# Eight-core hybrid conv/attention layer: four staging tiles for the convolution's output, respaced input pieces, and five kinds of stores moved to GpSimd's DMA queue

## The diff under test

The convolution's output gets four staging tiles, one per channel block, instead of two used alternately; block cb waits for the store of block cb of the chunk before. The four pieces of the `u4` load of a chunk (one for each tap offset, 540 KB read per piece) are issued behind K block 0 of chunk 2j + 2, K blocks 0 and 3 of chunk 2j + 3 and V block 1 of chunk 2j + 2, instead of behind the four K blocks of chunk 2j + 2. The stores of K, V (both forms), u, the convolution's output and the attention's output are issued by GpSimd, each at the same modelled time as before; the stores of Q, of the forget sums and of the halo stay on SyncE. Three start-up loads share one semaphore, and the waits on them are for all three.

```diff
--- before.py
+++ after.py
@@ -178,7 +178,7 @@
     m2 = B("m2", [128, CH], F32)
     lrs = B("lrs", [128, CH], F32)
     ust = [B(f"ust{i}", [128, CH], BF16) for i in range(2)]
-    cvst = [B(f"cvst{i}", [128, CH], BF16) for i in range(2)]
+    cvst = [B(f"cvst{i}", [128, CH], BF16) for i in range(4)]
     sq = B("sq", [128, 8, CH], BF16)
     th = [B(f"th{i}", [128, CH], F32) for i in range(2)]
     tmp = [B(f"tmp{i}", [128, CH], F32) for i in range(2)]
@@ -237,11 +237,11 @@
 
     d_x = [sem(f"d_x{g}") for g in range(8)]
     d_xp = [sem(f"d_xp{g}") for g in range(4)]
-    d_const, d_ident, d_xh, d_cwb, d_m32 = (sem("d_" + n) for n in ("const", "ident", "xh", "cwb", "m32"))
+    d_const, d_ident, d_halo = (sem("d_" + n) for n in ("const", "ident", "halo"))
     d_win = {n: sem("d_win" + n) for n in "kvqg"}
     d_kst, d_vst, d_qst, d_cst, d_ones, d_uh = (sem("d_" + n) for n in ("kst", "vst", "qst", "cst", "ones", "uh"))
     d_ust = [sem(f"d_ust{i}") for i in range(2)]
-    d_cvst = [sem(f"d_cvst{i}") for i in range(2)]
+    d_cvst = [sem(f"d_cvst{i}") for i in range(4)]
     d_u4 = [sem(f"d_u4_{i}") for i in range(4)]
     d_kr = [sem(f"d_kr{i}") for i in range(NKV)]
     d_vr = [sem(f"d_vr{i}") for i in range(NKV)]
@@ -866,7 +866,7 @@
         def halo():
             for k in range(8):
                 yield T["hsqgo"] + 1.2 * k
-                act.wait_ge(d_xh, 16)
+                act.wait_ge(d_halo, 48)
                 scalar.activation(out=sqh[:, k, :], in_=xh[:, k, :], func=AF.Square).then_inc(a_hsq, 1)
             yield T["hs",] + 0.3
             act.wait_ge(pe_hs, 1)
@@ -1114,11 +1114,11 @@
                     vector.tensor_tensor(out=A, in0=A, in1=lrs[:], op=ALU.mult).then_inc(v_A, 1)
 
                 def swish(cb, n):
-                    A, C, use = acc[:, cb, :], cvst[cb % 2], 2 * j + cb // 2
+                    A, C = acc[:, cb, :], cvst[cb]
                     dve.wait_ge(a_L, 4 * j + cb + 1)
                     vector.tensor_scalar(out=A, in0=A, scalar1=V(V_HG + cb), scalar2=V(V_HB + cb), op0=ALU.mult, op1=ALU.add).then_inc(v_A, 1)
                     dve.wait_ge(v_A, n + 1)
-                    dve.wait_ge(d_cvst[cb % 2], 16 * use)
+                    dve.wait_ge(d_cvst[cb], 16 * j)
                     vector.scalar_tensor_tensor(out=C[:], in0=m2[:], scalar=1.0, in1=A, op0=ALU.add, op1=ALU.mult).then_inc(v_C, 1)
 
                 yield ln_at(j, 0)
@@ -1299,9 +1299,9 @@
 
         def conv_weights():
             yield T["gate", 0, 3] + 2.0
-            pool.wait_ge(d_cwb, 16)
+            pool.wait_ge(d_halo, 48)
             n = chained(gpsimd.tensor_scalar(out=cwb[:], in0=cwb[:], scalar1=0.5, scalar2=None, op0=ALU.mult))
-            pool.wait_ge(d_m32, 16)
+            pool.wait_ge(d_halo, 48)
             for q in range(8):
                 yield T["gate", 0, 3] + 4.0 + 2.4 * q
                 pool.wait_ge(g_own, n)
@@ -1430,8 +1430,11 @@
                     if j in (0, LAST):
                         yield T["u4go", j] + 3.0 * s + 6.0
                     else:
-                        yield T["k", 2 * j + 2, s] + 0.5
-                        pool.wait_ge(pe_k, 4 * (2 * j + 2) + s + 1)
+                        c = 2 * j + 2
+                        at_, sem_, n = ((T["k", c, 0], pe_k, 4 * c + 1), (T["k", c + 1, 0], pe_k, 4 * c + 5), (T["k", c + 1, 3], pe_k, 4 * c + 8),
+                                        (T["v", c, 1], pe_v, 4 * c + 2))[s]
+                        yield at_ + 0.5
+                        pool.wait_ge(sem_, n)
                     pool.wait_ge(d_uh, 64)
                     for i in range(2):
                         pool.wait_ge(d_ust[i], 16 * (2 * j + 2))
@@ -1459,6 +1462,43 @@
                         pool.wait_ge(d_y[j % 2][g], 16 * (j // 2))
                     gpsimd.dma_start(out=x1[j % 2][:, 2 * g:2 * g + 2, :], in_=xT_d[2 * j + 1, :, 2 * g:2 * g + 2, :]).then_inc(d_x1[j % 2][g], 16)
 
+        def k_stores():
+            for j in range(NOWN):
+                yield T["k", 2 * j + 1, 3] + 3.0
+                pool.wait_ge(v_k, 8 * j + 8)
+                gpsimd.dma_start(out=k_s[j], in_=kst[:]).then_inc(d_kst, 16)
+
+        def v_stores():
+            for j in range(NOWN):
+                yield T["v", 2 * j + 1, 3] + 3.0
+                pool.wait_ge(v_v, 8 * j + 8)
+                pool.wait_ge(g_F, j + 1)
+                gpsimd.dma_start(out=v_s[j], in_=vst[:]).then_inc(d_vst, 16)
+                pool.wait_ge(v_raw, 4 * j + 4)
+                pool.wait_ge(v_set, 2)
+                gpsimd.dma_start(out=vd_s[j], in_=vraw[:]).then_inc(d_vraw, 16)
+
+        def u_stores():
+            for j in range(NOWN):
+                for cb in range(4):
+                    n = 4 * j + cb
+                    yield T["val", j, cb] + 2.0
+                    pool.wait_ge(v_u, n + 1)
+                    gpsimd.dma_start(out=u_s[j, cb * 128:(cb + 1) * 128, HALO:UW], in_=ust[n % 2][:]).then_inc(d_ust[n % 2], 16)
+
+        def conv_stores():
+            for j in range(NOWN):
+                for cb in range(4):
+                    yield ln_at(j, cb) + 5.5
+                    pool.wait_ge(v_C, 4 * j + cb + 1)
+                    gpsimd.dma_start(out=conv_s[cb * 128:(cb + 1) * 128, j * CH:(j + 1) * CH], in_=cvst[cb][:]).then_inc(d_cvst[cb], 16)
+
+        def attn_stores():
+            for j in range(NOWN):
+                yield T["tr", j, 3] + 1.5
+                pool.wait_ge(v_aT, 4 * j + 4)
+                gpsimd.dma_start(out=attn_s[:, j * CH:(j + 1) * CH].rearrange("(c p) t -> p c t", p=128), in_=aT[:]).then_inc(d_aT, 16)
+
         def ffn_weights():
             halves = [(o[i][:, n * a:n * a + n, :], w[i][:, n * a:n * a + n, :]) for i in range(NFG) for o, w, n in ((wg_b, wg_d, 4), (wu_b, wu_d, 4))
                       for a in range(2)]
@@ -1469,7 +1509,7 @@
                 gpsimd.dma_start(out=o, in_=w).then_inc(d_cast[n % 4], 16)
 
         interleave(setup(), causal(), forget(), conv_copies(), conv_weights(), mix_sums(), y_sums(), last_rows(), x_loads(), u_loads(),
-                   out_weights(), x1_loads(), ffn_weights())
+                   out_weights(), x1_loads(), k_stores(), v_stores(), u_stores(), conv_stores(), attn_stores(), ffn_weights())
 
 
     def sync_program(sync):
@@ -1493,25 +1533,9 @@
                     sync.dma_start(out=heads[:, 0, 1, :], in_=pt[0][0:64, 0:CH]).then_inc(d_ones, 16)
                     sync.dma_start(out=heads[:, 1:4, 0, :], in_=pt[0][0:64, 0:3 * CH].rearrange("p (r t) -> p r t", r=3)).then_inc(d_ones, 16)
             yield T["ss", 3] + 10.0
-            sync.dma_start(out=xh[:], in_=xh_d).then_inc(d_xh, 16)
-            sync.dma_start(out=cwb[:], in_=cw4_d).then_inc(d_cwb, 16)
-            sync.dma_start(out=m32[:], in_=m32_d).then_inc(d_m32, 16)
-
...
+            sync.dma_start(out=xh[:], in_=xh_d).then_inc(d_halo, 16)
+            sync.dma_start(out=cwb[:], in_=cw4_d).then_inc(d_halo, 16)
+            sync.dma_start(out=m32[:], in_=m32_d).then_inc(d_halo, 16)
 
         def q_stores():
             for j in range(NOWN):
@@ -1526,14 +1550,6 @@
                 for a in range(4):
                     row = c_s[j, :, 1 + a, 1, :] if a < 3 else c_s[j, :, 0, 0, :]
                     sync.dma_start(out=row.rearrange("h (b t) -> b h t", t=128), in_=cst[32 * a:32 * a + 32, :]).then_inc(d_cst, 16)
-
...
         def halo_stores():
             yield T["hval", 3] + 2.0
@@ -1541,19 +1557,6 @@
             for cb in range(4):
                 sync.dma_start(out=u_s[:, cb * 128:(cb + 1) * 128, 0:HALO].rearrange("j p t -> p j t"),
                                in_=uh[:, cb, :].rearrange("p (j t) -> p j t", j=NOWN)).then_inc(d_uh, 16)
-
...
         def k_loads():
             for j in range(NOWN):
@@ -1606,8 +1609,8 @@
         def mix_loads():
             for j in range(NOWN):
                 yield T["f_load", j] + 0.2
-                for i in range(2):
-                    sp.wait_ge(d_cvst[i], 16 * (2 * j + 2))
+                for i in range(4):
+                    sp.wait_ge(d_cvst[i], 16 * (j + 1))
                 sp.wait_ge(pe_a1, 8 * j)
                 sp.wait_ge(pe_g, 8 * LAST)
                 sync.dma_start(out=cv[:], in_=conv_s[:, j * CH:(j + 1) * CH].rearrange("(c p) t -> p c t", p=128)).then_inc(d_cv, 16)
@@ -1667,8 +1670,7 @@
 
         start = [max(T["c3", j], T["q", j, 3], T["k", 2 * j + 1, 3]) + 12.0 for j in range(NOWN)]
         unit_end = [steps_before(j, h) + 2 * u + 1 for j in range(NOWN) for h in range(NH) for u in range(j + 1)]
-        interleave(startup(), q_loads(), k_loads(), k_stores(), v_stores(), q_stores(), c_stores(), u_stores(), halo_stores(), conv_stores(),
-                   attn_stores(), mix_loads(), weight_loads(), y_stores())
+        interleave(startup(), q_loads(), k_loads(), q_stores(), c_stores(), halo_stores(), mix_loads(), weight_loads(), y_stores())
         for g in range(4):
             sp.wait_ge(d_y[0][g], 16 * (NOWN // 2))
```

## The computation

```python
BATCH, SEQ, D_MODEL = 4, 8192, 1024     # D_CONV = 512, 8 attention heads x 64, D_FF = 2816, conv width 31
h = rmsnorm(x, g_mix_pre[l])
a_val, a_gate, q, k, v, f_logit = jnp.split(h @ w_in[l], splits, axis=-1)
u = a_val * jax.nn.sigmoid(a_gate)                       # gated values
u = causal_depthwise_conv(u, conv_w[l], conv_b[l])       # width 31, per channel
conv_out = jax.nn.silu(layernorm(u, conv_ln_g[l], conv_ln_b[l]))
log_f = jax.nn.log_sigmoid(f_logit + b_forget[l])
attn = forgetting_attention(heads(q), heads(k), heads(v), log_f)   # causal, logits + sums of log_f
mix = jnp.concatenate([conv_out, attn_out], axis=-1) @ w_out[l]
x = x + rmsnorm(mix, g_mix_post[l])
h = rmsnorm(x, g_ffn_pre[l])
y = (jax.nn.silu(h @ w_gate[l]) * (h @ w_up[l])) @ w_down[l]
x = x + rmsnorm(y, g_ffn_post[l])
```

## The kernel as it stood

| | |
|---|---|
| time, 3 runs | 2545.17 us median (2537.01 to 2769.34) |
| profiled execution, its own time | 2534.8 us |
| its span on the slowest core | 2533.3 us (cores: 2508.2 to 2533.3) |
| TensorE matmul busy | 2280.0 us (90%) |
| ScalarE busy | 1654.4 us (65%) |
| VectorE busy | 1075.9 us (42%) |
| GpSimd busy | 460.7 us (18%) |
| SyncE's queue (q1) | 301.20 MB, 41.6% of the 16 DMA engines' span |
| GpSimd's queue (q0) | 84.34 MB, 15.7% |
| chain of waits, DMA conv_s<-s_cvst | 3% of the span |
| chain of waits, SyncE's queue at L1576 and L1579 | 2% and 1% |

### Profiler output for the unedited kernel

How to read it: one execution, slowest core, us unless ns; L and a number is a source line. 1 busy time by engine, 2 the same in 40 slices (tenths; PEclk the granted TensorE clock), 3 DMA queues, 4 the chain that set the end, 5 groups by cost and what they waited for, 6 DMA issues and landing times.

```text
span 2533.3 us, 54265 instructions; the slowest of 8 cores (2508.2 to 2533.3 us)
## 1 busy us (share of the span) xinstructions
PE 2280.0 (90%) x19692; PEld 1062.5 (42%) x19692; DVE 1075.9 (42%) x1713; ACT 1654.4 (65%) x1905; POOL 460.7 (18%) x635
## 2 busy tenths in 40 slices
PE   4986887888979888999999999999999999999996
PEld 1443343444434434444444444444444444444442
DVE  3534443544344535425334424343442453444553
ACT  3156585867767768777778777777777777751311
POOL 0121221112111210013113102301311310321401
PEclk9897898989989999999999999999999999999998
DMA  6855666666656675555664664564574466445453
GB/s 156 200 137 134 162 166 140 163 147 166 171 141 163 134 171 139 146 173 125 173 179 108 183 186 113 145 210 107 154 205 126 113 179 186 106 140 185 136 173 102
DMA packets 229584, 389.01 MB, mean 154 GB/s; under 512 B 25168, under 2 KB 155728, under 8 KB 227152
## 3 DMA queue, kind: packets, MB, share of 16 engines
q1 hardware_dynamic: 196096, 301.20, 41.6%
q0 software_dynamic: 33232, 84.34, 15.7%
HBM read 354.64 MB, written 72.81 MB: 169 GB/s over the span
## 4 chain that ended last, share of the span: by engine, by line
PE 64%; ACT 10%; DMA 7%; SPq 6%; issue 6%; DVE 5%; POOL 2%; ACTq 0%; DVEq 0%; POOLq 0%
PE pbig L301 56%; PE pbig L660 8%; ACT s_pt L815 5%; DMA conv_s<-s_cvst 3%; DMA s_qo<-q_s 2%; SPq L1576 2%; SPq L1579 1%; POOL s_ssA L1383 1%; ACT L850 1%; DMA s_at<-attn_s 1%; DVE s_x L1208 1%; DVE s_hT L1180 1%; DVE s_tmp L1204 1%; ACT s_rstd L850 1%; DMA s_kmask<-kmask 1%
## 5 line engine op out<-in xcount | busy, mean ns | idle before, releaser
L815 ACT ACTIVATE s_pt<-pbig,s_btab 128x1024 bf16<-128x1024 f32 x1024 | 1090.6, 1110 | 300.9 <-PE pbig L660 299.7
L301 PE MATMUL pbig<-s_h,s_wr 128*128 128x512 bf16 x2816 | 653.9, 381 | 1.6 <-DVE s_sa L1228 1.0
L660 PE MATMUL pbig<-s_qo,s_kr 64*128 64x512 bf16 x2048 | 331.3, 386 | 109.3 <-ACT s_pt L815 82.3
L301 PEld LDWEIGHTS pbig<-s_vr,s_pt 128*128 128x128 bf16 x8832 | 310.7, 98 | 214.0 <-issue 212.9
L301 PE MATMUL pbig<-s_vr,s_pt 128*128 128x65 bf16 x8832 | 374.9, 196 | 15.8 <-POOL s_pt L1364 15.6
L301 PEld LDWEIGHTS pbig<-s_h,s_wr 128*128 128x128 bf16 x2816 | 261.8, 98 | 287.0 <-issue 9.8
L1228 DVE SCALAR_TENSOR_TENSOR s_sa<-s_th,pbig 128x512 f32<-128x512 f32 x176 | 120.9, 687 | 361.5 <-ACT s_th L975 361.4
L301 PE MATMUL pbig<-s_actA,s_wr 128*128 128x512 bf16 x1024 | 246.6, 383 | 0.0
L1383 POOL TENSOR_TENSOR s_ssA<-s_ssA,s_sqr 128x512 f32<-128x512 f32 x98 | 133.3, 1361 | 508.3 <-ACT s_sqr L947 390.8
L660 PEld LDWEIGHTS pbig<-s_qo,s_kr 64*128 64x128 bf16 x2048 | 74.7, 94 | 356.4 <-issue 355.3
L975 ACT ACTIVATE s_th<-pbig 128x512 f32<-128x512 f32 x176 | 105.0, 597 | 148.8 <-PE pbig L301 148.0
(11 more groups left out here) (145 smaller groups left out, 2130.9 us busy)
## 6 DMA issues: line engine op xcount, KB each, us to landing
s_wr<-wg_b SPq DMA_DIRECT2D x88, 512.0 KB, 5.8
s_wr<-wu_b SPq DMA_DIRECT2D x88, 512.0 KB, 6.5
s_wr<-wd_b SPq DMA_DIRECT2D x128, 352.0 KB, 3.7
s_vr<-v_s SPq DMA_DIRECT2D x224, 130.0 KB, 6.8
s_kr<-k_s SPq DMA_DIRECT2D x224, 128.0 KB
s_xs<-xT POOLq DMA_DIRECT2D x48, 512.0 KB, 6.4
s_u<-u_s POOLq DMA_DIRECT2D x32, 540.0 KB, 10.6
s_x<-xT POOLq DMA_DIRECT2D x32, 512.0 KB, 9.1
```

Source lines behind the costliest of these rows:

```text
L301: return tensor.matmul(out, lhsT=lhsT, rhs=rhs, start=start, stop=stop, **kw)
L660: ins = tensor.matmul(pb[b], lhsT=kring[un % NKV][r:r + 64, k0:k0 + 128], rhs=qo[hn % NQ][r:r + 64, :], start=True, stop=True)
L815: scalar.activation(out=pt[g % NPT][:, 1024 * half:1024 * half + 1024], in_=pflat[:, 1024 * half:1024 * half + 1024], func=AF.Exp, bias=bt ...
```

## Expected

It took TensorE as nearly always busy from 1080 us, leaving gains only between about 130 and 1080 us, chiefly the staging-tile stall. Terms: 40 + 18 + 5 - 12 - 12 = 39 us, from 2545 to 2506 us, range 2460 to 2550.

## Measured

Change in run time: -1.1%.

The changed kernel takes 2511.0 us (2505.57 to 2525.18, 4 runs), the kernel before 2545.89 us in the same comparison: the ratio is 0.9892, 95% interval 0.9862 to 0.9922. The ratio is worked out from the executions compared and isn't the quotient of the two medians, which would be 0.9863. The profiled execution took 2505.57 us.

The account below looks back on a forecast made before the run.

Parts of the forecast that it names:

- The staging wait would go, worth 40 us: Convolution output: four tiles remove VectorE's waits for the store before reusing a staging tile; 40 of 44.4 us counted as gain.
- The clock would give back another 18 us: TensorE, 130 to 1080 us: without the pause the clock falls less; 6 us a stretch, half over six stretches, 18 us.
- SyncE's loads would come sooner without the stores, 5 us: SyncE's queue: loads of K and V no longer queue behind stores, counted as 5 us gained.
- SyncE's queue stuck at the stores, VectorE waiting behind it, TensorE idle behind VectorE: Convolution stall: SyncE stuck 16.78 us at two stores, VectorE waits, small drains and exponentials queue, TensorE idles 13.76 us.
- GpSimd's new work would cost 12 us in front of the masks: GpSimd: 96 more issues and new waits before the causal masks, for which TensorE already waits 15.6 us; 12 us charged.
- Part would come back as late loads of K, V and Q, 12 us: DMA traffic stays the same, so part of the stall reappears as late loads of K, V and Q; 12 us back.
- way to 2610 us: GpSimd waits for VectorE or queue room ahead of masks and x loads, 2 us at 64 heads: 128 lost against 63 gained.

## Review

### Why the prediction was right in its time and wrong in four of its five terms

The main cause of the gain of 1.1% is the second pair of staging tiles for the convolution's output. With four tiles and nothing else the kernel took 0.9864 of the time before (0.9826 to 0.9903), at least as much as the whole change brought (0.9892, interval 0.9862 to 0.9922). Moving the five kinds of stores to GpSimd alone gave 0.9938, and spacing the four pieces of the `u4` load alone 0.9955. Added to four tiles, the moved stores gave 0.9868 and the spacing 0.9876, nothing that can be told from the tiles alone. With only the two extra tiles taken out of the whole change, a core took 2514.5 us on average against 2497.2 with them and 2529.3 before: over half of the gain went with them.

- **The staging wait would go, worth 40 us: right.** VectorE's wait of 44.4 us on the slowest core (40.7 as the mean of the eight) fell to zero. Its cost on TensorE was nearly one to one: with four tiles alone the first FFN matmul started 36.7 us earlier (mean of the cores). A wait of an engine that is busy only 42% of the span cost nearly the full time, because VectorE's short jobs for TensorE stand behind it in the fixed order. The longest of these waits on the slowest core of the kernel before shows it, with ScalarE and then TensorE idle behind it for as long:

```profile
398.53 0.69 DVE L1122 SCALAR_TENSOR_TENSOR s_cvst<-s_m,s_acc 128x512 bf16<-128x512 f32 x1 [13.81 <-DMA conv_s<-s_cvst]
...
399.42 0.26 ACT L888 ACTIVATE s_et<-s_zt 128x64 f32<-128x64 f32 x1 [13.79 <-DVE s_zt L1029]
...
402.50 0.61 PE L660 MATMUL pbig<-s_qo,s_kr 64*128 64x512 bf16 x2 [13.76 <-ACT s_pt L815]
```

  TensorE's wait for the drain of K fell from 21.2 to 3.1 us and its waits for the exponentials, whose engine had itself been waiting for VectorE, from 88.2 to 75.0 us (means of the cores, the whole change). The Trainium skill says in its page "Perfetto Trace Analysis", section "Optimization Strategy", that the same gap coming back for a stretch, on the engine that should be saturated, can mean that there isn't enough SBUF or PSUM for the next tile. The trace agrees, with the wait itself one engine away from TensorE: on the slowest core VectorE waited once in each of 8 chunks, for 0.6 to 13.8 us, and the waits went with two more tiles.

- **The clock would give back another 18 us: wrong in size.** TensorE's busy time fell by 1.8 us on the slowest core (2280.0 to 2278.2) and by 5.4 us as the mean of the cores (2270.6 to 2265.2). From 390 to 510 us the clock was 0.99 instead of 0.91, but much of the low mean was the pause itself. Over the stall from 382 to 403 us the mean was 0.73, with TensorE working only 7.24 of these 21 us. From 392 to 402 us, inside the pause, the clock was at its lower level (0.50, 1.2 GHz), as it was from 403 to 408 us with TensorE at work again, and from 409 us on at its upper level (1.00, 2.4 GHz). The rows give the busy time (and instructions) of TensorE's matmuls, its weight loads, VectorE, ScalarE and GpSimd, then the clock, DMA share and GB/s:

```profile
392.00:402.00 10.00, 0.00 (x0) 0.00 (x0) 1.39 (x3) 2.44 (x4) 0.00 (x0) 0.50 0.51 119
403.00:408.00 5.00, 4.61 (x30) 2.81 (x29) 0.95 (x2) 3.41 (x5) 0.00 (x0) 0.50 0.03 8
409.00:411.00 2.00, 2.00 (x25) 0.91 (x24) 1.29 (x4) 0.98 (x2) 0.70 (x3) 1.00 0.00 0
```

  Only the second of these rows cost matmul time. The prediction scaled the stretch's busy time by the stretch's mean clock, as if the matmuls had run at that mean (98 us at 0.92, which is 91 us at 0.99 and not 92), and so counted part of the pause a second time. It also took half of such a gain for each of six stretches; from 270 to 390 us the clock was lower after the change (0.88 against 0.93).

- **SyncE's loads would come sooner without the stores, 5 us: wrong.** With five kinds of stores gone, SyncE still stood 8.30 us at a single load of V, and its issues of over 2 us added up to more than before (362 against 301 us, means of the cores, from 130 to 1080 us); with four tiles alone they were at 370 us already. Nor was there much to win at K and V: TensorE waited 0.5 us for their loads before and 1.0 after (means of the cores). Its waits for Q, the convolution's output and the attention's output rose from 24.3 to 45.6 us (means of the cores). The page "DMA: Bandwidth & Descriptors" of the Trainium skill states, in the section "Issuing engines are not separate DMA queues", that DMAs started by ScalarE, SyncE or GpSimd run on the same 16 DMA engines. The trace is in line with it: 389.01 MB moved in both kernels, and the shares of the 16 engines' span that the two queues took add up to 57.3% before (41.6 and 15.7) and 57.7% after (38.0 and 19.7).

- **SyncE's queue stuck at the stores, VectorE waiting behind it, TensorE idle behind VectorE: right, and the link that mattered was the tile.** With four tiles alone SyncE still got stuck (11.91 us at one pair of stores, slowest landing 19.0 us as before), and TensorE was busy 14.50 of 16 us meanwhile. The stuck queue cost little once no tile had to come back through it.

- **GpSimd's new work would cost 12 us in front of the masks: not seen.** TensorE's wait for the masks fell from 15.6 to 9.9 us on the slowest core (14.0 to 11.8 as the mean), though GpSimd's busy time rose by 53.1 us. The new issues took 0.54 to 0.81 us each (the convolution's and the attention's output). The forecast's way to 2610 us, GpSimd standing 2 us at each of the 64 heads ahead of masks and loads, did not open.

- **Part would come back as late loads of K, V and Q, 12 us: right in kind, too low.** TensorE's waits for Q, the convolution's output and the attention's output rose by 21.3 us (24.3 to 45.6, means of the cores), those for K and V hardly (0.5 to 1.0). With the tiles alone the three reached only 28.6 us, so it is the other two parts that brought most of the rise. The part of it behind the start of the FFN is smaller: of the 36.6 us by which the FFN started earlier 30.4 were left at its last stage, while with the tiles alone it was 36.7 and 37.2.

The forecast of 2506 us against 2511.0 thus rests on one term that was right and, by luck, on errors that cancelled: 18 + 5 us of gains of which some 5 came, 12 us for GpSimd that weren't charged, and late loads that cost more than was put down for them. What stays open is why the late loads grow with the moved stores and with the spacing, and how much of the halved staging wait (40.7 to 21.0 us) the spacing turned into time with two tiles: a core took 7.5 us less on average (2521.8 against 2529.3), but its one profiled execution, the longest of the six compared, shows no earlier start of the FFN.

### What to carry to other kernels

When a wait for a staging tile shows up in chunk after chunk on an engine whose fixed order also carries short jobs for TensorE, don't discount it for that engine's low busy share: here 40.7 us of it were worth 36.7. Look first for room for more tiles, which removed the wait here without making the transfer any quicker. Moving the transfer to another queue or spreading its competitors shortened the same wait, so these parts did not add up (0.9864, 0.9938 and 0.9955 alone, 0.9892 together). Price the clock from TensorE's work at the lower level after the pause, not from a stretch's mean clock, which holds the pause too.

### What the runs showed of the hardware

- The issue of a plain HBM load or store on SyncE isn't of a fixed length: the same kind of instruction took 0.32 us at best and up to 12.4 us for the convolution's store in the kernel before; a load of V was held for 8.30 us in the kernel after. On GpSimd's queue the same store took 0.54 to 0.60 us to issue, 32 times out of 32, in the kernel after. The rows of this store, kernel before and kernel after (shortest, median and longest issue in ns):

```profile
L1550 SPq DMA_DIRECT2D conv_s<-s_cvst x32: 319/320/12442, 238.8 to 1075.1; - x32
```

```profile
L1494 POOL DMA_DIRECT2D conv_s<-s_cvst x32: 539/547/596, 233.5 to 1038.2; - x32
```

- The steady issue on GpSimd helped only while the tiles were short: the moved stores gave 0.9938 with two tiles, and with four 0.9868 against 0.9864 without them. In the whole change the convolution's stores landed in 5.1 us (median) instead of 6.0 and in at most 8.8 instead of 19.0 (slowest cores); with the input pieces close together it was 7.0 and 11.3. With four tiles nobody waited for any of them.

- The mean granted clock of a stretch holds the engine's pauses: in the longest stall of the kernel before it was 0.50 from 392 to 402 us, in which no matmul ran, 0.50 from 403 to 408 us, with TensorE busy for 4.61 of 5 us, and 1.00 from 409 us on. The mean from 382 to 403 us was 0.73.
